# Part of the low halves of the down weights made by ScalarE and an accumulating transfer

**Profile.** One profiled execution on the slowest core, in us unless ns is written; L12 is line 12 of the kernel. 1 busy time (PEld: TensorE's weight loads), 2 busy tenths in 40 slices (PEclk: granted clock), 3 DMA queues, 4 the chain that ended last, 5 costly groups with the idle time before them and its releaser, 6 DMA issues.

```text
span 1870.0 us, 35652 instructions
## 1 busy us (share of the span) xinstructions
PE 1844.9 (99%) x10528; PEld 1613.3 (86%) x10528; DVE 1464.1 (78%) x3510; ACT 1005.2 (54%) x1678; POOL 633.0 (34%) x626
## 2 busy tenths in 40 slices
PE   7999999999999999999999999999999999999998
PEld 6878899998888888888899988899998888888887
DVE  5879999998677766667577789999998676667676
ACT  5655554455465565555444455554455455655554
POOL 1405777778710000000102104777777710000000
PEclk9999999999999999999999999999999999999999
DMA  7985666666678778986859845666666678777775
GB/s 232 344 296 172 190 189 183 186 180 198 192 244 242 241 242 281 289 304 198 303 163 327 287 164 163 192 192 182 184 185 190 193 231 248 240 241 241 242 242 186
DMA packets 159646, 420.65 MB, mean 225 GB/s; under 512 B 32443, under 2 KB 66267, under 8 KB 159036
## 3 DMA queue, kind: packets, MB, share of 16 engines
q1 hardware_dynamic: 130844, 371.32, 64.4%
q0 software_dynamic: 28704, 48.07, 7.6%
HBM read 382.30 MB, written 37.00 MB: 224 GB/s over the span
## 4 chain that ended last, share of the span: by engine, by line
PE 94%; DVE 3%; DMA 2%; ACT 1%; issue 1%; SPq 0%; POOL 0%; DVEq 0%; POOLq 0%; ACTq 0%
PE psum L1491 21%; PE psum L1493 21%; PE psum L1492 21%; PE psum L1517 19%; PE psum L1521 10%; PE psum L1739 1%; DVE w_lo L831 1%; DMA raw<-in_query 1%; PE psum L1706 1%; DMA g_t<-gates 1%; DVE big L905 0%; DMA raw<-in_attn_units 0%; PE psum L1607 0%; PE psum L1596 0%; PE psum L1628 0%
## 5 line engine op out<-in xcount | busy, mean ns | idle before, releaser
L519 ACT CAST w_hi<-raw 128x1024 fp32r<-128x1024 f32 x636 | 669.1, 1053 | 308.5 <-PE psum L1493 284.1
L453 POOL DMA_INDIRECT gates<-whole,address x512 | 558.3, 1090 | 251.3 <-issue 157.1
L1491 PE MATMUL psum<-w_hi,l_hi 128*128 128x512 f32 x1152 | 452.6, 393 | 1.7 <-DVE l_lo L1416 0.7
L1493 PE MATMUL psum<-w_hi,l_lo 128*128 128x512 f32 x1152 | 449.1, 390 | 0.0
L1492 PE MATMUL psum<-w_lo,l_hi 128*128 128x512 f32 x1152 | 448.8, 390 | 0.0
L831 DVE TENSOR_TENSOR w_lo<-raw,w_hi 128x1024 fp32r<-128x1024 f32 x348 | 421.9, 1219 | 30.9 <-ACT w_hi L519 30.9
L1517 PE MATMUL psum<-x_both,w_hi 128*128 128x512 f32 x1616 | 407.5, 394 | 0.0
L1517 PEld LDWEIGHTS psum<-x_both,w_hi 128*128 128x128 f32 x1616 | 290.5, 189 | 51.9
L742 ACT COPY big<-psum 128x256 f32<-128x256 f32 x256 | 95.3, 372 | 352.3 <-PE psum L1521 229.8
L847 DVE TENSOR_TENSOR w_lo<-raw,w_hi 128x512 fp32r<-128x512 f32 x392 | 266.7, 684 | 22.2 <-ACT w_hi L519 19.3
L1491 PE MATMUL psum<-x_both,w_hi 128*128 128x256 f32 x960 | 274.7, 286 | 6.4 <-DVE x_both L893 4.5
(11 more groups left out here) (156 smaller groups left out, 1591.2 us busy)
## 6 DMA issues: line engine op xcount, KB each, us to landing
raw<-in_down SPq DMA_DIRECT2D x256, 512.0 KB
raw<-in_up SPq DMA_DIRECT2D x256, 512.0 KB
raw<-in_sg_units SPq DMA_DIRECT2D x72, 512.0 KB
gates<-zeros POOLq DMA_DIRECT2D x64, 512.0 KB, 7.1
g_t<-gates SPq DMA_DIRECT2D x248, 128.0 KB, 4.3
raw<-in_query SPq DMA_DIRECT2D x32, 512.0 KB
raw<-in_attn_units SPq DMA_DIRECT2D x20, 512.0 KB
gates<-whole,address POOLq DMA_INDIRECT x512
```

The source lines that it names most:

```text
L453: pool.indirect_dma_start(flat, bass.IndirectOffsetOnAxis(address[:, TOPK * m + k:TOPK * m + k + 1], 0), whole[:, t, head, k:k + 1], None, ...
L519: act.copy(w_hi[n % SPLIT][:, :], raw[n % RAW][:, :]).then_inc(hi_done, 1)
L1491: pe.matmul(out_ap, hi_s, hi_m, start=start, stop=False)
L1493: return pe.matmul(out_ap, lo_s, hi_m, start=False, stop=stop)
```

**Old kernel.**

- median of three runs: 1925.58 us (1925.45 to 1926.43)
- the profiled execution, span: 1870.0 us
- TensorE (PE) busy: 1844.9 us, 99%
- VectorE (DVE) busy: 1464.1 us, 78%
- ScalarE (ACT) busy: 1005.2 us, 54%
- GpSimd (POOL) busy: 633.0 us, 34%
- chain that ended last: 94% on TensorE
- bytes moved by DMA: 420.65 MB, 225 GB/s

**Reference program.**

```python
def peer(h, w_query, sub_keys, expert_down, expert_up):
    x = h.reshape(T, D)                                   # T = 256 tokens, D = 1024
    q = (x @ w_query).reshape(T, PEER_HEADS, 2, D_HALF)
    s = jnp.einsum('thcd,hckd->thck', q, sub_keys)
    s1, i1 = lax.top_k(s[:, :, 0], PEER_TOPK)
    s2, i2 = lax.top_k(s[:, :, 1], PEER_TOPK)
    cand = (s1[..., :, None] + s2[..., None, :]).reshape(T, PEER_HEADS, PEER_TOPK * PEER_TOPK)
    cidx = (i1[..., :, None] * N_KEYS + i2[..., None, :]).reshape(T, PEER_HEADS, PEER_TOPK * PEER_TOPK)
    top_s, pos = lax.top_k(cand, PEER_TOPK)
    idx = jnp.take_along_axis(cidx, pos, axis=-1)
    gate = jax.nn.softmax(top_s, axis=-1)
    a = jax.nn.gelu(jnp.einsum('cd,chkd->chk', xc, expert_down[ic]))
    return jnp.einsum('chk,chkd->cd', a * gc, expert_up[ic])

def reference(...):
    h = x
    for i in range(DEPTH):                                # DEPTH = 2
        hn = rms_norm(h, mix_norm_g[i])
        h = h + (windowed_gqa_attention if i % 2 == 0 else chunked_spatial_gating)(hn, ...)
        h = h + peer(rms_norm(h, ffn_norm_g[i]), ...)
    return rms_norm(h, final_norm_g)
```

**Modification.** In every fourth unit (the last of its group) of groups 7 to 20 of each layer, 14 units a layer, ScalarE writes the negated, rounded weights into `w_lo`, one unit earlier than the low part is due. GpSimd, at its next count of used units, issues a transfer from `raw` into `w_lo` that adds. VectorE leaves out its two half subtractions for these units. TensorE waits for the high part and the landed transfer there, and the load that follows in this `raw` buffer waits for the same two. Left out of the diff are four places in TensorE's program where a wait on `lo_done` is put through `low_ready` or `lows`.

```diff
--- before.py
+++ after.py
@@ -88,6 +88,19 @@
     for first, stop, of_four in PAIRED:
         if first <= n // GROUP < stop:
             return n % GROUP in {0: (), 2: (0, 2), 4: (0, 1, 2, 3)}[of_four]
+
+
+MOVED_GROUPS, MOVED_COLUMN = range(7, 21), 3
+
+
+def moved(n):
+
+    return n // GROUP in MOVED_GROUPS and n % GROUP == MOVED_COLUMN
+
+
+def moved_until(n):
+
+    return sum(moved(m) for m in range(n))
 
 
 def paired_until(n):
@@ -246,6 +259,8 @@
         landed = [sem(f"landed{s}") for s in range(RAW)]
         hi_done = sem("hi_done")
         lo_done = sem("lo_done")
+        low_begun = sem("low_begun")
+        low_moved = sem("low_moved")
         used = sem("used")
         p1_read = sem("p1_read")
         l_hi_done = sem("l_hi_done")
@@ -328,6 +343,14 @@
 
         l0 = [dict(mix=0, up=MIX_OPERANDS), dict(mix=MIX_OPERANDS + NK, up=MIX_OPERANDS + NK + FT)]
 
+        def lows(n):
+
+            return n + 1 - sum(moved(g - e["down"]) for e in unit0 for g in range(e["down"], e["up"]) if g <= n)
+
+        def moves(layer, n):
+
+            return 16 * (layer * moved_until(NK) + moved_until(n + 1))
+
         block = ctx.enter_context(nc.Block())
 
 
@@ -336,7 +359,7 @@
             def load(n, source, i=0):
 
                 if not (isinstance(i, int) and n < RAW):
-                    sp.wait_ge(lo_done, i * GROUP + (n - RAW + 1))
+                    sp.wait_ge(lo_done, i * GROUP + lows(n - RAW))
                 sp.dma_start(raw[n % RAW][:, :], source).then_inc(landed[n % RAW], 16)
 
             def stream(first, count, source, start=0):
@@ -366,7 +389,31 @@
                         sp.dma_start(h_kept, h.rearrange("p t d -> p (t d)")).then_inc(h_stored, 16)
                     load(u["query"] + c, queries(0, c))
                 stream(u["query"], QUERY_UNITS, queries, 1)
-                stream(u["down"], NK, rows(down_units[layer]))
+                downs = rows(down_units[layer])
+
+                def load_behind_moved(c, i):
+
+                    n = u["down"] + c
+                    slot = raw[n % RAW]
+                    if c == MOVED_COLUMN:
+                        sp.wait_ge(hi_done, i * GROUP + (n - RAW + 1))
+                        sp.wait_ge(low_moved, i * 16 + 16 * (layer * moved_until(NK) - MOVED_GROUPS.start))
+                    else:
+                        at = u["down"] + GROUP * MOVED_GROUPS.start + c
+                        sp.wait_ge(lo_done, i * (GROUP - 1) + (lows(at) - (GROUP - 1) * (MOVED_GROUPS.start + 1)))
+                    sp.dma_start(slot[:, :], downs(i, c)).then_inc(landed[n % RAW], 16)
+
+                with sp.Fori(0, MOVED_GROUPS.start + 1) as i:
+                    for c in range(GROUP):
+                        load(u["down"] + c, downs(i, c), i)
+                with sp.Fori(MOVED_GROUPS.start + 1, MOVED_GROUPS.stop + 1) as i:
+                    for c in range(GROUP):
+                        load_behind_moved(c, i)
+                with sp.Fori(MOVED_GROUPS.stop + 1, NK // GROUP) as i:
+                    for c in range(GROUP):
+                        n = u["down"] + c
+                        sp.wait_ge(lo_done, i * GROUP + (lows(n + GROUP * MOVED_GROUPS.stop) - GROUP * (MOVED_GROUPS.stop + 1)))
+                        sp.dma_start(raw[n % RAW][:, :], downs(i, c)).then_inc(landed[n % RAW], 16)
 
                 def up_weights(c, i):
                     load(u["up"] + c, up_units[layer][:, bass.ds((i * GROUP + c) * D, D)], i)
@@ -449,7 +496,14 @@
                         pool.wait_ge(added[layer][t], 16 * TOPK * head)
                     for k in range(TOPK):
                         if k % 2 == 0:
-                            pool.wait_ge(used, unit0[layer]["query"] + PACE_FROM[m] + k // 2)
+                            at = PACE_FROM[m] + k // 2
+                            pool.wait_ge(used, unit0[layer]["query"] + at)
+                            n = at - QUERY_UNITS + 2
+                            if moved(n):
+                                pool.wait_ge(low_begun, moves(layer, n) // 16)
+                                pool.dma_start(w_lo[(unit0[layer]["down"] + n) % SPLIT][:, :].bitcast(F32),
+                                               raw[(unit0[layer]["down"] + n) % RAW][:, :], accum_op=ALU.add
+                                               ).then_inc(low_moved, 16)
                         pool.indirect_dma_start(flat, bass.IndirectOffsetOnAxis(address[:, TOPK * m + k:TOPK * m + k + 1], 0),
                                                 whole[:, t, head, k:k + 1], None, element_offset=P * t
                                                 ).then_inc(added[layer][t], 16)
@@ -741,9 +795,18 @@
                     half = T if paired(n) else 0
                     act.copy(acts[:, n, :], psum[:, 4 + n % P1_BANKS, half:half + T]).then_inc(p1_read, 1)
 
+                def begin_low(n):
+
+                    s = u["down"] + n
+                    act.wait_ge(landed[s % RAW], 16 * (s // RAW + 1))
+                    act.wait_ge(used, s - SPLIT + 1)
+                    act.activation(w_lo[s % SPLIT][:, :], raw[s % RAW][:, :], ACT.Copy, scale=-1.0).then_inc(low_begun, 1)
+
                 searched = SLOTS_FROM + SLOT * (ITEMS - FIRST_ITEMS + 1)
                 for n in range(searched):
                     split_hi(u["down"] + n + AHEAD)
+                    if moved(n + AHEAD + 1):
+                        begin_low(n + AHEAD + 1)
                     item = (n - SLOTS_FROM) // SLOT + FIRST_ITEMS - 1
                     if n >= SLOTS_FROM and (n - SLOTS_FROM) % SLOT == 1:
                         names(item)
@@ -1317,17 +1380,20 @@
 
                     if n and paired(n - 1):
                         sum_of(n - 1)
-                    split_lo_halves(u["down"] + n + AHEAD)
+                    if not moved(n + AHEAD):
+                        split_lo_halves(u["down"] + n + AHEAD)
 
                 def low_first(n):
 
                     if n and paired(n - 1):
                         sum_of(n - 1)
-                    split_lo_half(u["down"] + n + AHEAD, 0)
+                    if not moved(n + AHEAD):
+                        split_lo_half(u["down"] + n + AHEAD, 0)
 
                 def low_second(n):
 
-                    split_lo_half(u["down"] + n + AHEAD, 1)
+                    if not moved(n + AHEAD):
+                        split_lo_half(u["down"] + n + AHEAD, 1)
 
                 low(0)
                 a = sides_places(3, a)
@@ -1492,11 +1558,20 @@
                 pe.matmul(out_ap, hi_s, lo_m, start=False, stop=False)
                 return pe.matmul(out_ap, lo_s, hi_m, start=False, stop=stop)
 
+            def low_ready(n, i=0):
+
+                for layer, e in enumerate(unit0):
+                    if e["down"] <= n < e["up"] and moved(n - e["down"]):
+                        pe.wait_ge(hi_done, n + 1)
+                        pe.wait_ge(low_moved, moves(layer, n - e["down"]))
+                        return
+                pe.wait_ge(lo_done, i * GROUP + lows(n))
+
             def transposed(n, bank, read, i=0, group=GROUP, norm=None, amid=None):
 
 
                 s = n % SPLIT
-                pe.wait_ge(lo_done, i * group + (n + 1))
+                low_ready(n, i)
                 if read is not None:
                     pe.wait_ge(p1_read, read)
                 for at, k in enumerate(TURN_ORDER):
@@ -1516,7 +1591,7 @@
                 for k in range(KD):
                     pe.matmul(psum[:, 4 + bank, :], w_hi[s][:, k * P:k * P + P], x_both[:, k, :, :].rearrange("p b t -> p (b t)"),
                               start=k == 0, stop=False)
-                pe.wait_ge(lo_done, i * GROUP + (n + 1))
+                low_ready(n, i)
                 for k in range(KD):
                     ins = pe.matmul(p1[bank], w_lo[s][:, k * P:k * P + P], x_hi[:, k, :], start=False, stop=k == KD - 1)
                 ins.then_inc(used, 1)
...
```

More of the change, by code:

```diff
@@ L1679, in v_columns @@
                                 s = (u["mix"] + 4 * c + n) % SPLIT
-                                pe.wait_ge(lo_done, i * 8 + (u["mix"] + 4 * c + n + 1))
+                                pe.wait_ge(lo_done, i * 8 + lows(u["mix"] + 4 * c + n))
                                 for kk in range(2):
@@ L1776, in _ @@
                 for c in range(GROUP):
-                    pe.wait_ge(lo_done, u["up"] + c + 1)
+                    low_ready(u["up"] + c)
                     pe.wait_ge(l_lo_first, GROUP * layer + c + 1)
```

**After the run.** New time over old: 1.0222, so slower.

| | median | range |
|---|---|---|
| before, same chip | 1925.51 us | 1923.68 to 1926.43 us, 4 runs |
| after | 1964.99 us | 1961.86 to 1969.63 us, 4 runs |

The ratio is 1.0222, 95% interval 1.0206 to 1.0238: slower by 39 us between the two medians, by 43 us according to the ratio. The time lies in the predicted range of 1925 to 1998 us, 10 us above the predicted 1955 us.

The account below looks back on a forecast made before the run. TensorE was taken to bound the kernel, so VectorE's relief wins 0 us; a new wait, short by 1.4 us 28 times (39 us), was taken as 30 us on 1925.6 us: 1955 us predicted, range 1925 to 1998.

Parts of the forecast that it names:

- VectorE's relief wins nothing: Where the change acts, TensorE sets the time, so 38 us less VectorE and some 29 us more ScalarE win 0 us.
- The landing: Before 28 units TensorE waits for the accumulating transfer: 7.1 us from issue to landing against 5.7 us available, short 1.4 us.
- The issue comes late: On GpSimd eight indirect stores want 11.6 us, plus a further issue, where four units give 11.4 us; lateness not sized.
- The sum: Whole kernel: 39 us of new TensorE waits, taken as 30 us since an on-chip transfer may land sooner; 1955 us predicted.
- gross term: TensorE's new waits before the 28 units, 1.4 us each, 39 us in all, before allowing for a sooner landing.
- base: Kernel before, 1925.6 us: matmuls fill all of three forty-microsecond stretches of the first layer, with no TensorE waits listed there.
- The held raw buffer: Late landings hold back the next load of the same raw slot, but that load has four units of room.
- The way to the other side: Transfer lands within 5 us, TensorE never waits, time stays at 1925.6 us; chance of within 0.2% was 0.29.

**Why the prediction was right.**

The main cause of the loss is that TensorE waits for the accumulating transfer to land, before each of the 28 units whose low half it makes (the moved units). In the changed kernel the first matmul that reads the result starts 7.0 us after the issue on average, the issue comes 0.97 us after TensorE has begun the unit two before, and those two units last 5.7 us: 7.0 + 0.97 - 5.7 = 2.3 us short, 28 times, and the trace has 62 us of gaps before these units, where a second profile of the kernel before (span 1928.9 us) has 7 us. With the same instructions and waits but 16 of the 1024 columns in the transfer, the loss falls from 2.22% (2.06 to 2.38%) to 0.64% (0.40 to 0.87%). With the whole transfer kept but TensorE not waiting for it, it is 0.96% (0.64 to 1.27%). Without a transfer it is 0.07% (-0.05 to 0.20%). So the wait is the larger part of the loss, and some 0.9% comes with the transfer even unwaited for, a cost that the prediction did not have as a term. How much of this 0.9% is in the loss of the changed kernel, where the wait also gives the other engines time, is not shown.

- **VectorE's relief wins nothing: right.** The prediction said that TensorE bounds the stage and that 38 us less on VectorE and some 29 us more on ScalarE touch nothing (the pages have 30 and 29 us). With no transfer, and these two changes kept, the kernel took the time of before.
- **The landing: right in mechanism and nearly in size.** The prediction took 7.1 us from a clearing store of 512 KB in the same queue; the transfer took 7.0 us to the first matmul, its last packet ending at 6.5 us. That it stays on the chip did not make it quicker: it took 2.7 us of the sixteen DMA engines, a load of as many bytes 1.8 us. The page "DMA: Bandwidth & Descriptors" of the Trainium skill, section "Anatomy of one DMA — SWDGE (gpsimd) path", fits a transfer issued from GpSimd by 2.0 us plus the bytes over 436,000 per microsecond, an estimate of 3.2 us for 512 KB. The trace does not agree: its mean is 6.5 us to the last packet, beside the loads and with adding. By that page TensorE would not have waited, since 3.2 and 0.97 us fit into 5.7 us.
- **The issue comes late: right, but only in part for the reason given.** The prediction said that eight indirect stores and one more issue on GpSimd want more than the time of four units, so that the transfer is issued late; it did not size this. In the changed kernel the lateness was 0.97 us on average, and 19 of the 28 issues came within 0.65 us, probably because TensorE's own waits gave GpSimd time to catch up. With half of the columns in the transfer it was 2.1 us, with 16 columns 3.8 us, but before 17 of those last 28 issues GpSimd had been idle for over 0.5 us, waiting, mostly for TensorE's count. How much a full queue adds is not shown. A transfer of 16 columns that TensorE did not wait for cost 0.54% (0.35 to 0.73%).
- **The sum: its gross term was too small and its base was wrong.** The prediction had 1.4 us times 28, 39 us, and took off 9 us for a faster landing. The trace has 62 us of gaps and 12 us in the moved units. Most of these 12 us lie in six moved units that ran in part at the lower of the two clock levels, 1.2 GHz, after a gap: a granted clock of 0.50 in all of the one that began at 257.25 us, after TensorE had stood idle for 3.51 us; it took 5.26 us in place of 2.88 us. That is 74 us against 12 us in the second profile of the kernel before. But the prediction also read from one profile that TensorE never idles, and timed executions of the kernel before are 55 us longer than that profile. In the second profile 58.6 us are lost in the down stages to small delays in many units; 46.8 us of them lie away from the moved units and the units before them, and in the changed kernel only 11.4 us are left there, probably since the other engines catch up while TensorE waits: ScalarE evicted 36 of 254 units over 2 us after the start of the next, against 97 in the second profile of before. So 62 us more are lost at the moved units and 35 us fewer elsewhere, 27 us net; the spans of the two profiles differ by 31.5 us. Two errors, a gap counted too short and an idle-free base, partly cancelled; that the 1955 us fell only 10 us short is in part luck.
- **The held raw buffer: right that it costs nothing here.** The prediction gave the next load four units of room after a late landing. In the changed kernel ScalarE's negated passes, which read the raw weights four units on, never stood idle for their load. The room is smaller than said, though: with the transfer kept and TensorE not waiting for it, these passes waited for their load 17 times, 50.7 us in all. Even that did not set the time: with the transfer reading another buffer, so that the raw buffer came free early, the loss was 0.88% (0.59 to 1.16%) against 0.96%.
- **The way to the other side, a landing within 5 us, did not come.** At 3.3 us to the first matmul, with 16 columns, 0.64% stayed, 0.1% more than with the same small transfer and no wait, which is within the noise; the trace still has 24 us lost before the moved units, with the issue 3.8 us after the start of the unit two before.

What stays open: how the 0.9% of a transfer that TensorE does not wait for divides between the bytes and GpSimd's issue (0.54% with few bytes, 0.96% with all, with overlapping intervals), why GpSimd issues later the shorter the transfer is, and what the scattered 58.6 us of the kernel before are.

**What to carry to other kernels.**

Here work was moved from a busy engine to a DMA, but the busy engine was not the one waited for: taking the work off VectorE was worth nothing, and a few microseconds of latency came onto TensorE's path. Count the time from the event that lets the transfer be issued to its landing, with the issuer's own lateness, and compare it with the units of work in between: 7.0 + 0.97 us did not fit into two units, 5.7 us. And set the profiled span beside the timed runs before reading "never waits" from a profile: 1870.0 against 1925.5 us was a warning that stood in the table.

**What the runs showed of the hardware that was not expected.**

- Two profiled executions of the same kernel differed by 59 us in span (1870.0 and 1928.9 us). In the longer one ScalarE, which evicts a unit when TensorE's count tells that it is done, did so up to 7.8 us after TensorE's records show the start of the next unit, in the first never more than 0.4 us. In one case the records have that start at 334.72 us, ScalarE's eviction came at 341.10 us and GpSimd's next store at 341.34 us, after 1.74 us of idleness. Whether the counts came late or the records are early, no run shows.
- A shorter landing came with a later issue: 7.0, 5.4 and 3.3 us to the first matmul for 1024, 512 and 16 columns, with 0.97, 2.1 and 3.8 us before the issue, so the sums were 8.0, 7.5 and 7.1 us.
- An accumulating transfer of 512 KB took 2.7 us of all sixteen DMA engines, a plain load of the same size 1.8 us. Its first packet came 3.0 us after the issue, its last ended at 6.5 us.
- With the transfer reading another idle buffer, so that the raw buffer came free early and its next load could go out, and TensorE still waiting for the landing, the ratio to before was 1.0324 against 1.0222 for the change. The first matmul came 7.8 us after the issue instead of 7.0 us.
